# One block from the retention to the experts, with the output weights split inside the retention

### What is the reference?

```python
xn = rms_norm(x, mix_norm_g)
proj = xn @ w_in                          # qa, ka, va, qb, kb, vb, gb, qc
out_a = chunked_relpos_attention(...)     # 512 columns of the mix
ret = head_group_norm(chunkwise_retention(qbh, kbh, vbh), ret_gn_g)
out_b = silu(gb) * ret                    # 256 columns
out_c = memory_cross_attention(qc, ...)   # 256 columns
h = x + concatenate([out_a, out_b, out_c]) @ w_out
hn = rms_norm(h, ffn_norm_g)
y = h + hierarchical_moe(hn, ...)         # best group, two experts in it, SwiGLU
```

### What was edited?

Semaphores of the attention are cleared after the attention, and the retention, the output projection and the experts share one block. A new class `Mixer` holds the tiles and semaphores of the output projection from the start of the retention. The rows of `w_out` are split during the retention's tiles 2 to 7. In the last two tiles the first three mix tiles are loaded, tile 0 is turned and split, and half of its products (`M.products(pe, 0, 0, ...)`) runs in two parts inside the last tile; the other half comes behind it. The last tile forms no state update, and VectorE does `qTC` ahead of the store of the tile before. The router's constants are loaded after the last mix store. Output, weight and activation tiles are placed over tiles that have served by then.

```diff
 @@ Core
-    def reuse_sems(self):
-        self.nc.clear_and_free_semaphores(self.sems)
+    def reuse_sems(self, kept):
+        self.nc.clear_and_free_semaphores(self.sems[kept:])
         self.nc.all_engine_barrier()
...
+class Mixer:
...
+    def load_m(self, sp, t, stored):
+        sp.wait_ge(stored, 16 * (t + 1))
+        if t >= self.B:
+            sp.wait_ge(self.xt_done, t - self.B + 1)
+        sp.dma_start(self.m[t % self.B][:], self.d["mix"][t * P:(t + 1) * P, :]).then_inc(self.m_in[t % self.B], 16)
...
+    def split_hi(self, act, k):
+        act.wait_ge(self.w_in[k // 2], 32)
+        act.activation(self.wh[k][:], self.raw[:, k, :], ACT.Copy).then_inc(self.w_hi, 1)
+    def split_lo(self, dve, k):
+        dve.wait_ge(self.w_hi, k + 1)
+        dve.tensor_tensor(self.wl[:, k, :], self.raw[:, k, :], self.wh[k][:].bitcast(F32), ALU.subtract).then_inc(self.w_lo, 1)
+    def turn(self, pe, t):
+        pe.wait_ge(self.m_in[t % self.B], self.loads(t))
+        if t:
+            pe.wait_ge(self.xt_lo, t)
...
+    def products(self, pe, t, half, ks=range(KD)):
+        cols = slice(512 * half, 512 * half + 512)
+        for k in ks:
+            if t == 0 and half == 0:
+                pe.wait_ge(self.w_lo, k + 1)
+            m = slice(k * P, (k + 1) * P)
+            mm = product(pe, self.sums(t, half), (self.mTh[:, t % self.B, m], self.mTl[:, t % self.B, m]),
+                         (self.wh[k][:, cols], self.wl[:, k, cols]), k == 0, k == KD - 1)
...
 @@ phase_bc, sync
             for t in range(NT):
-                sp.dma_start(w_out_row(raw, t), rows(d["w_out"], KD)[:, t, :]).then_inc(w_out_in, 16)
+                for k in range(2 * t, min(2 * t + 2, KD)):
+                    M.load_w(sp, k)
...
+                if t == LAST - 1:
+                    sp.wait_ge(ssx_done, NT)
+                    M.load_m(sp, 0, mix_out)
+                    pj.wait_full(sp, LAST, QC)
+                    M.load_m(sp, 1, mix_out)
+                    M.load_x(sp, 0)
+                    M.load_x(sp, 1)
+                    M.load_m(sp, 2, mix_out)
                 sp.wait_ge(mix_done, 2 * t + 2)
                 sp.dma_start(d["mix"][t * P:(t + 1) * P, AW:D], mixt[:]).then_inc(mix_out, 16)
-            sp.wait_ge(w_out_in, 16 * KD)
-            sp.wait_ge(mix_out, 16 * NT)
 @@ phase_bc, scalar
+                if t == LAST - 1:
+                    act.wait_ge(xt_lo, NT)
+                    M.split_hi(act, 4)
+                    M.split_hi(act, 5)
                 if t + 1 < NT:
                     take(t + 1, QK)
...
+                if 4 <= t + 2 < 8:
+                    M.split_hi(act, t - 2)
+                if t >= LAST - 1:
+                    M.turned_hi(act, t - (LAST - 1))
...
+                if t == LAST - 1:
+                    M.split_hi(act, 6)
+                    M.split_hi(act, 7)
 @@ phase_bc, tensor
                 if t + 1 < NT:
                     project(t + 1, QK)
+                else:
+                    pj.wait_hi(pe, LAST, QC)
+                    pe.wait_ge(M.xt_lo, 1)
+                    M.products(pe, 0, 0, range(5))
...
                 if t + 1 < NT:
                     project(t + 1, VG)
+                else:
+                    M.products(pe, 0, 0, range(5, KD))
...
+                if t == LAST - 1:
+                    M.turn(pe, 0)
...
+            M.turn(pe, 1)
+            M.products(pe, 0, 1)
 @@ phase_bc, vector
+                if t == LAST:
+                    M.split_lo(dve, 6)
                 dve.wait_ge(rc_done, t + 1)
...
-                if t:
+                if t == LAST:
+                    norm(t - 1)
+                    M.split_lo(dve, 7)
+                elif t:
                     norm(t - 1)
                     finish(t - 1)
                 tr.wait_full(dve, t, QCT)
                 dve.tensor_scalar(qTC[:], tiles(TR[:, 0:CW]), gqc8[:], None, ALU.mult).then_inc(tr.lo, 1)
+                if t == LAST:
+                    finish(t - 1)
...
+                if t == LAST:
+                    break
+                if 3 <= t < 6:
+                    M.split_lo(dve, t - 3)
+                if t == LAST - 1:
+                    for k in (3, 4, 5):
+                        M.split_lo(dve, k)
+                    M.turned_lo(dve, 0)
...
+            M.residual(dve, 0, 0)
+            center(LAST)
+            cent_sums(LAST)
+            M.turned_lo(dve, 1)
+            norm(LAST)
+            finish(LAST)
+            M.residual(dve, 0, 1)
 @@ phase_o, tensor
-            pe.wait_ge(ident_in, 16)
-            turn_mixed(0)
-            w_out(0, 0)
-            turn_mixed(1)
-            w_out(0, 1)
-            pe.wait_ge(wg_set, 1)
 @@ build
             phase_a(c, d, B)
-            phase_bc(c, d, raw, B)
-        c.reuse_sems()
-        experts = Experts(c, d, raw)
-        phase_oe(c, d, experts)
+            c.reuse_sems(kept)
...
+            block = st.enter_context(nc.Block())
+            phase_bc(c, d, block, B, M)
...
+            phase_o(c, d, block, M, st, B, ids, btab, ptab, routed, ids_in, planned, X, E)
+            phase_e(c, d, block, st, btab, ptab, ids, planned, X, E)
```

More of the change, by code:

```diff
@@ L74, in sem @@
         return self.sems[-1]
-    def reuse_sems(self):
-        self.nc.clear_and_free_semaphores(self.sems)
+    def reuse_sems(self, kept):
+        self.nc.clear_and_free_semaphores(self.sems[kept:])
         self.nc.all_engine_barrier()
-        self.sems = []
+        self.sems = self.sems[:kept]
     def psum(self, name, banks=1):
@@ L939, with __init__, loads, load_w @@
 assert NT == KD
[L942 to L950, removed]
+class Mixer:
+    B = 2
+    def __init__(self, c, d, base, high, low_x, ident, xTh, xTl, x_place):
+        nc, KB = c.nc, 1024
+        at = lambda name, shape, offset, dt=F32: nc.alloc_sbuf_tensor_at("o_" + name, shape, dt, offset=offset)
+        self.d, self.ident, self.mTh, self.mTl = d, ident, xTh, xTl
+        self.raw, self.wl = at("w_raw", [P, KD, D], base), at("wl", [P, KD, D], base, F32R)
+        places = [base + 32 * KB + 4 * KB * k for k in range(4)] + [low_x, low_x + 4 * KB] + [high, high + 4 * KB]
+        self.wh = [at(f"wh{k}", [P, D], places[k], F32R) for k in range(KD)]
+        self.m = [at("m0", [P, D], x_place), at("m1", [P, D], high + 8 * KB)]
+        self.x = at("x", [P, 2, D], high + 12 * KB)
+        self.h, self.hn = at("h", [P, 2, D], high + 20 * KB), at("hn", [P, 2, D], high + 28 * KB)
+        s_ = lambda name: c.sem("o_" + name)
+        self.m_in, self.x_in, self.h_out, self.hn_out = ([s_(f"{n}{b}") for b in range(self.B)] for n in ("m_in", "x_in", "h_out", "hn_out"))
+        self.xt_done, self.xt_hi, self.xt_lo, self.ht_done = map(s_, ("xt_done", "xt_hi", "xt_lo", "ht_done"))
+        self.y_done, self.h_done, self.hn_done = map(s_, ("y_done", "h_done", "hn_done"))
+        self.w_in = [s_(f"w_in{i}") for i in range(KD // 2)]
+        self.w_hi, self.w_lo = map(s_, ("w_hi", "w_lo"))
+        self.XT, self.Y = c.bank2[0], c.bank2[1]
+        self.FIRST = (c.bank[1], c.bank[0])
+    def loads(self, t):
+        return 16 * (t // self.B + 1)
+    def load_w(self, sp, k):
+        sp.dma_start(self.raw[:, k, :], rows(self.d["w_out"], KD)[:, k, :]).then_inc(self.w_in[k // 2], 16)
+    def load_m(self, sp, t, stored):
[3 more added lines that the diff above has]
+        sp.dma_start(self.m[t % self.B][:], self.d["mix"][t * P:(t + 1) * P, :]).then_inc(self.m_in[t % self.B], 16)
+    def load_x(self, sp, t):
+        if t >= self.B:
+            sp.wait_ge(self.h_done, 2 * (t - self.B + 1))
+        sp.dma_start(self.x[:, t % self.B, :], self.d["x"][t * P:(t + 1) * P, :]).then_inc(self.x_in[t % self.B], 16)
+    def split_hi(self, act, k):
[8 more added lines that the diff above has]
+            pe.wait_ge(self.xt_lo, t)
+        xs = self.m[t % self.B][:].rearrange("p (m k) -> p k m", k=KD)
+        for k in range(KD):
+            mm = pe.transpose(self.XT[:, k * P:(k + 1) * P], xs[:, k, :], self.ident[:])
+        mm.then_inc(self.xt_done, 1)
+    def turned_hi(self, act, t):
+        act.wait_ge(self.xt_done, t + 1)
+        if t >= self.B:
+            act.wait_ge(self.y_done, 2 * (t - self.B + 1))
+        act.activation(self.mTh[:, t % self.B, :], self.XT[:], ACT.Copy).then_inc(self.xt_hi, 1)
+    def turned_lo(self, dve, t):
+        dve.wait_ge(self.xt_hi, t + 1)
+        dve.tensor_tensor(self.mTl[:, t % self.B, :], self.XT[:], self.mTh[:, t % self.B, :].bitcast(F32), ALU.subtract).then_inc(self.xt_lo, 1)
+    def sums(self, t, half):
+        return self.Y[:, 512 * half:512 * half + 512] if t else self.FIRST[half][:]
+    def products(self, pe, t, half, ks=range(KD)):
[6 more added lines that the diff above has]
+                         (self.wh[k][:, cols], self.wl[:, k, cols]), k == 0, k == KD - 1)
+        if ks[-1] == KD - 1:
+            mm.then_inc(self.y_done, 1)
+    def residual(self, dve, t, half):
+        b = t % self.B
```

(149 more changed lines are left out.)

4 lines of the change are left out of this document (removed).

### What did one profiled run look like?

How to read it: one execution, slowest core, us unless ns; L and a number is a source line. 1 busy time by engine, 2 the same in 40 slices (tenths; PEclk the granted TensorE clock), 3 DMA queues, 4 the chain that set the end, 5 groups by cost and what they waited for, 6 DMA issues and landing times.

```text
span 1322.2 us, 18074 instructions
## 1 busy us (share of the span) xinstructions
PE 1183.9 (90%) x6152; PEld 996.6 (75%) x6152; DVE 873.5 (66%) x1088; ACT 720.4 (54%) x840; POOL 355.7 (27%) x373
## 2 busy tenths in 40 slices
PE   5799999987899997599937999999999999999994
PEld 4688888876788876488836888877787778777873
DVE  5456555665344553446576988888888888888881
ACT  5355554556333331222235777777777777777772
POOL 0422211201242341111121432333233323333331
PEclk9999999998899996699968999999999999999997
DMA  7211110352122210365416999999999999999972
GB/s 272 80 41 41 40 41 25 92 227 65 64 82 70 72 49 24 122 217 197 175 60 255 384 370 371 363 358 366 361 356 352 360 365 355 360 361 366 354 257 76
DMA packets 60945, 279.32 MB, mean 211 GB/s; under 512 B 15184, under 2 KB 16992, under 8 KB 36320
## 3 DMA queue, kind: packets, MB, share of 16 engines
q1 hardware_dynamic: 51168, 261.85, 52.4%
q0 software_dynamic: 9728, 16.82, 5.1%
HBM read 265.75 MB, written 29.65 MB: 223 GB/s over the span
## 4 chain that ended last, share of the span: by engine, by line
DMA 27%; PE 16%; DVE 8%; issue 4%; ACT 3%; POOL 0%; SPq 0%; POOLq 0%; DVEq 0%; ACTq 0%
DMA weights_raw<-w_gate_dram 25%; DVE expert_l L1827 5%; PE pair L98 4%; PE pair L99 4%; PE pair L100 4%; DVE e_xtl L2047 3%; ACT e_xth L1945 2%; PE pair L1560 1%; PE bank L1595 1%; DMA e_xg<-hn_dram,row_ids 1%; PE pair L1992 0%; POOL row_dram L1493 0%; DMA row_dram<-o_pair,o_dest 0%; DMA e_ident<-ident_dram 0%; DMA row_ids<-row_dram 0%
## 5 line engine op out<-in xcount | busy, mean ns | idle before, releaser
L1827 DVE TENSOR_TENSOR expert_l<-weights_raw,expert_h 128x2048 fp32r<-128x2048 f32 x192 | 428.9, 2284 | 19.4 <-ACT expert_h L1823 19.3
L1823 ACT ACTIVATE expert_h<-weights_raw 128x2048 fp32r<-128x2048 f32 x192 | 366.2, 1914 | 137.3 <-DMA weights_raw<-w_gate_dram 81.3
L98 PE MATMUL pair<-expert_h,e_xth 128*128 128x512 f32 x512 | 206.9, 404 | 25.0 <-DVE e_xtl L2047 25.0
L99 PE MATMUL pair<-expert_l,e_xth 128*128 128x512 f32 x512 | 201.6, 394 | 0.0
L100 PE MATMUL pair<-expert_h,e_xtl 128*128 128x512 f32 x512 | 201.5, 394 | 0.0
L98 PEld LDWEIGHTS pair<-expert_h,e_xth 128*128 128x128 f32 x512 | 97.3, 190 | 53.9 <-issue 29.6
L1921 POOL DMA_INDIRECT out_dram<-e_y,e_ix_y x32 | 98.5, 3078 | 137.0 <-ACT e_y L1955 135.9
L100 PEld LDWEIGHTS pair<-expert_h,e_xtl 128*128 128x128 f32 x512 | 96.8, 189 | 22.0
L99 PEld LDWEIGHTS pair<-expert_l,e_xth 128*128 128x128 f32 x512 | 97.0, 189 | 18.6
L98 PE MATMUL pair<-expert_h,e_hth 128*128 128x512 f32 x256 | 103.0, 402 | 1.9 <-DVE e_htl L2051 1.9
L100 PE MATMUL pair<-expert_h,e_htl 128*128 128x512 f32 x256 | 101.0, 394 | 0.0
(11 more groups left out here) (294 smaller groups left out, 2397.0 us busy)
## 6 DMA issues: line engine op xcount, KB each, us to landing
weights_raw<-w_gate_dram SPq DMA_DIRECT2D x64, 1024.0 KB, 12.6
weights_raw<-w_up_dram SPq DMA_DIRECT2D x64, 1024.0 KB, 12.9
weights_raw<-w_down_dram SPq DMA_DIRECT2D x64, 1024.0 KB, 12.9
a_raw<-w_in_dram SPq DMA_DIRECT2D x8, 768.0 KB, 11.3
b_raw<-w_in_dram SPq DMA_DIRECT2D x8, 640.0 KB, 11.9
a_xt<-x_turned_dram SPq DMA_DIRECT2D x8, 512.0 KB, 3.3
a_x<-x_dram SPq DMA_DIRECT2D x8, 512.0 KB, 4.2
b_xt<-x_turned_dram SPq DMA_DIRECT2D x8, 512.0 KB, 3.4
```

The costliest lines, as they stand in the source:

```text
L98: pe.matmul(out, ah, bh, start=first, stop=False, skip_group_check=True)
L99: pe.matmul(out, ah, bl, start=False, stop=False, skip_group_check=True)
L1823: act.activation(self.part(self.h, j), self.part(self.raw, j), ACT.Copy).then_inc(self.hi[j], 1)
L1827: eng.tensor_tensor(self.part(self.l, j), self.part(self.raw, j), self.part(self.h, j).bitcast(F32), ALU.subtract).then_inc(self.lo[j], 1)
```

### How long did it take before?

| | us |
|---|---|
| median of 3 runs | 1324.27 (1319.71 to 1324.79) |
| the profiled execution | 1323.94 |
| its span | 1322.2 |
| TensorE matmuls busy | 1183.9 (90%) |
| TensorE weight loads busy | 996.6 (75%) |
| VectorE busy | 873.5 (66%) |
| ScalarE busy | 720.4 (54%) |
| mean granted TensorE clock | 0.953 |

### What was predicted before the run?

The stretch was taken as bound by waits, TensorE in short chains at half clock, not throughput. 26 us gained, less 1 us for clearing and 1 us for late constants, gave 24 us: 1324 - 24 = 1300 us, range 1291 to 1309.

### Faster or slower?

The kernel now needs 1.7% less time.

| | before | after |
|---|---|---|
| median, us | 1324.53 (4 runs) | 1301.72 (4 runs, 1299.73 to 1302.48) |
| ratio | | 0.9833, 95% interval 0.9807 to 0.9859 |
| the profiled execution, us | 1323.94 | 1301.74 |
| its span, us | 1322.2 | 1300.0 |
| mean granted TensorE clock | 0.953 | 0.964 |

The change saves 22.8 us; 1300 us was forecast. TensorE's busy time does not shrink: the gain is time in which it waited. The 40 slices of the page after, 32.5 us each, show it in the slice 17, where PEclk is 9 and TensorE has 9 tenths. The page before has 6 and 5 there.

The account below looks back on a forecast made before the run.

Parts of the forecast that it names:

- the weight splits go into tiles where VectorE is half idle, so they are hidden: Retention tiles, TensorE 97% busy and VectorE about half: the moved splits (6.89 us for six of eight on VectorE) should be hidden.
- clearing the semaphores in front of the retention costs 1 us: Semaphore clearing moves from behind the retention to in front of it, where it was given 1 us.
- the stretch shrinks by 29 us if TensorE runs at full clock, by 18 us at half, so by 26 us: Last retention tile to output tile 1: start near 534 at full clock, near 546 at half, instead of 563.67; 26 us chosen between.
- behind the stretch comes a chain without slack, so the shift reaches the end, less 1 us for constants loaded late: After output tile 1 begins: TensorE-bound, then weight-bound, so the gain reaches the end; router constants issued after the last store cost 1 us.
- The way to slower: 16 splits wholly on the retention's chain (about 17 us), halved clock, clearing and constants 5 us: 22 against 18 gained, 1328 us; chance 0.02.

### Why was the prediction right?

**The main cause.** The change saved 22.8 us (1324.53 to 1301.72 us) because what TensorE waited for between the last retention tile and the second output tile was taken out of that stretch; from the last tile's first transposes to the turn of the third mix tile it fell from 55.1 us to 26.7 us. Undoing parts of the change splits it up. One block instead of two, with the first mix tiles loaded ahead, tile 0 turned ahead and a shorter last retention tile (no state update, `qTC` before the store): 10.9 us, 2.1 us of them in that tile. The weight splits in the retention: 6.2 us. Half of output tile 0's products inside the last tile: 9.1 to 11.4 us in two traces of the changed kernel, of which 5.6 us are the matmuls' own time and at least 3.5 us the clock.

**The step "the weight splits go into tiles where VectorE is half idle, so they are hidden".** Right for six of the eight. With the eight splits and the products behind the retention, the kernel took 1317.35 us; with the splits in the retention and the products still behind, 1310.89 us. Between these two the retention up to its last tile is equally long (191.8 and 191.9 us). The two splits in the last tile were not hidden: VectorE does one before the normalised queries and one before `qTC`, TensorE waits for both, and the memory products end 23.9 us after the tile's start and not 21.9 us. They cost 2.1 us, which the forecast put at nothing.

**The step "clearing the semaphores in front of the retention costs 1 us".** Right: from the last attention store to the retention's first load it was 2.51 us before and 3.44 us after.

**The step "the stretch shrinks by 29 us if TensorE runs at full clock, by 18 us at half, so by 26 us".** The mechanism is right; the 26 us was a choice between two bounds and not a sum. The stretch shrank by 28.5 us, and by 26.3 us in a second pair of traces. Output tile 1 began 27.5 us earlier in the first, where the forecast had 25 us. The reason given, that TensorE still pauses for the queries and the softmax, is what the trace shows: the granted clock was 0.67 and 0.65 from 515 to 525 us and full after it. With the 24 products of output tile 0 taken out of the last tile TensorE paused 4.62 us and ran at half clock from 515 to 535 us, and the kernel took 1310.89 us. With the same products done there, thrown away and done again behind, it took 1305.83 us: more matmuls, 5.1 us less. The Trainium skill has the rule in "TensorE: Matmul & The Clock Gate", section "HAM oscillation — how this bites in real kernels": waits between groups of matmuls let the gate drop, and the next group starts cold. By that rule the products in the tile do double duty, and the traces agree.

**The step "behind the stretch comes a chain without slack, so the shift reaches the end, less 1 us for constants loaded late".** This was mis-sized. The term was 1 us; the loss behind the stretch was 5.4 us (27.5 us at the third mix tile, 22.2 us at the first expert). Three delays make it up, 5.9 us by their sum. TensorE stood 1.99 us before the turn of the fourth mix tile, since the constants loaded late held up VectorE and with it a store in front of that load; with this load alone moved ahead the pause was gone and the kernel took 1299.69 us (1301.72 us without, timed apart). In a second trace of the changed kernel this pause was 0.59 us. A steady output tile took 15.22 us and not 14.95 us, near 2 us over the stage, as every product took 0.234 us and not 0.228 us. And the gather of the first expert's rows took 8.72 us and not 6.73 us; why is open. That the sum came out so close is in part luck, because the two errors have opposite signs: 2.5 us more gained up to the second output tile, 4.4 us more lost behind it.

**The way to slower** needed all 16 operations of the splits (eight on ScalarE, eight on VectorE) on the retention's chain, some 17 us, and the clock at half. Only those of the last tile landed there and cost 2.1 us. The clock was at half for some 7 us in one trace of the changed kernel and 10 us in the other, against some 40 us of the kernel before.

### What carries over to other kernels?

Between two stages add up, from the last result of one to the first steady product of the next, what a single engine does alone; here 26.6 us of such work stood open. Merging the blocks and loading ahead gave 8.8 us of it, of 28.5 us gained in the stretch. Work that is moved ahead into a half-idle engine is hidden only where nobody waits behind it: six weight splits cost nothing, and two in front of results that TensorE waited for cost 2.1 us. When independent matmuls are at hand, put them into the waits of a short chain: 24 of them were worth their own 5.6 us and 3.5 us or more of clock. Follow the queue order behind the stretch as well: loads that a merged stage issues late, and a prefetch that stands behind a store, took back part of the gain.

### What did the runs show of the hardware?

- The clock fell after a pause of 3.67 us in the kernel before and of 4.62 us with the products taken out, and stayed at full after a pause of 1.12 us in the changed kernel, where it was at half behind the next one, of 2.05 us. It also fell inside a stretch in which TensorE was busy with short matmuls (128x64) in the second trace of the changed kernel and in two variants (2.90, 2.89 and 2.69 us for the same 16 matmuls), and not in the first (2.00 us). What decides it stays open; between the two traces of the changed kernel the stretch differs by 2.3 us.
- A 128x512 float32r product with its weight load started every 0.427 us at the half clock. The Trainium skill, "TensorE: Matmul & The Clock Gate", section "Wait — 56ns, not 53.3ns?", gives 426.7 ns for back-to-back matmuls of 512 columns there, and this trace agrees. At the full clock it gives 215.7 ns; here it was 0.228 to 0.229 us in the output projection and experts of the kernel before and 0.234 us in the changed one, in two traces of each, so the measurement differs from the page, and it decides.
- The first gather of 128 rows took 6.73 and 6.68 us in two traces of the kernel before, 8.72 and 7.66 us in two of the changed one and 6.88 to 7.87 us in the variants. In the first trace of either kernel the loads of the next expert's weights were issued right behind it. What sets its time stays open.
